# Result stores waited for in the next program, own banks per tile in the last one, and another order of fetches and weights

### What does the change do?

Sample program: the loads of tile rows and of weights alternate and the wait on `loads` in SyncE's list is gone; `poolw` gets a semaphore of its own, waited for just before its use, so `loads` counts six; the split of blocks 3, 4 and 5 moves one place forward each on both engines. Attention: SyncE's fetch order is 8, 9, 4, 10, 5, 6, 7, 11, with the cache loads after block 10 and the raw w_out blocks after block 7 as before. The ring `res` lies in memory that outlives the program, so its stores are waited for in the last program instead: by SyncE before it reads the results, and by GpSimd before it zeroes `ys`, which lies on the ring. Last program: turned rows, split rows and merged rows have a bank or buffer per tile; the lists of all engines are put in another order.

```diff
-        n_loads, n_setup = 7, 9
+        n_loads, n_setup = 6, 9
...
+            rows_in(0)
             weights(0)
+            rows_in(1)
             weights(1)
-            sp.wait_ge(loads, n_loads * 16)
+            rows_in(2)
             weights(2)
             weights(3)
...
                 turn(2)
+                pe.wait_ge(poolw_in, 16)
...
                 weights_high(2)
+                weights_high(3)
...
-                weights_high(3)
+                weights_high(4)
...
-                weights_high(4)
                 weights_high(5)
...
                 weights_low(2)
+                weights_low(3)
...
-                weights_low(3)
+                weights_low(4)
...
-                weights_low(4)
+                weights_low(5)
...
-                weights_low(5)
```

```diff
-            for b in [blocks[n] for n in (4, 8, 5, 9, 6, 10, 7, 11)]:
+            for b in [blocks[n] for n in (8, 9, 4, 10, 5, 6, 7, 11)]:
...
-                if b.t in (5, 7):
-                    ahead(sp, (b.t - 5) // 2)
+                if b.t in (10, 7):
+                    ahead(sp, (10 - b.t) // 3)
...
-            for slot, sem in enumerate(stored):
-                pool.wait_ge(sem, 16 * stores(slot, len(blocks) - 1))
-
+
+        io["parts_stored"] = [(sem, 16 * stores(slot, len(blocks) - 1)) for slot, sem in enumerate(stored)]
```

In `finish`, SyncE:

```diff
+            sp.dma_start(y3, io["y_rows"][own_rows(0), :]).then_inc(y3_in, 16)
+            for sem, count in io["parts_stored"]:
+                sp.wait_ge(sem, count)
             for k in range(3):
                 sp.dma_start(stats[:, :, k, :], ...)
...
             parts(0)
-            sp.dma_start(y3, io["y_rows"][own_rows(0), :]).then_inc(y3_in, 16)
+            parts(1)
             sp.wait_ge(c_zero, 4)
             sp.dma_start(ys[0:TS, BW:], io["y_rows"][OWN:, :]).then_inc(ys_in, 16)
-            parts(1)
```

More of the change, by code:

```diff
@@ L375, in _, with rows_in @@
             load(small[:, :], io["mixer_w"].broadcast_to([P, 2 * D + BW + 2 * H]))
-            for t in range(PARTIAL):
+            def rows_in(t):
                 sp.dma_start(sums[:, t, 0:3 * BW], io["y_rows"][t * P:(t + 1) * P, :]).then_inc(y_in[t], 16)
@@ L693, in _ @@
             act.dma_start(convw[:, :, :], io["conv_w_fm"]).then_inc(loads, 16)
-            act.dma_start(poolw[:, :, :], io["pool_w"][0].rearrange("g c d -> c g d")).then_inc(loads, 16)
+            act.dma_start(poolw[:, :, :], io["pool_w"][0].rearrange("g c d -> c g d")).then_inc(poolw_in, 16)
             for state, name in ((SB, "state_delta"), (SC, "state_hgrn")):
@@ L3672, in attend_classes @@
             ("PT_ready", 2), ("o_done", 1), ("res_ready", 1), ("key_ps", 1), ("key_rows", 1))}
-        stored, keys_out = [semaphore(f"stored{n}") for n in range(RING)], semaphore("keys_out")
+        keys_out = semaphore("keys_out")
+        stored = io["out_rows"].stored
         def need(eng, name, b, k=None):
@@ L4003, in finish @@
         top, wgt, dens, den = sb("top", [P, 2, NT, H]), sb("wgt", [P, NT, 3, H]), sb("dens", [P, NT, 3, H]), sb("den", [P, 2, NT, H])
-        yA = [sb(f"yA{n}", [P, BW]) for n in range(2)]
-        ys, xs, finalw_s = rows.spare[0:RQ, CACHE_W:CACHE_W + DM], sb("xs", [P, QUARTER]), sb("finalw_s", [P, QUARTER])
+        ys, xs, finalw_s = rows.spare[0:RQ, 0:DM], sb("xs", [P, QUARTER]), sb("finalw_s", [P, QUARTER])
         rstd = sb("rstd", [P, NT + 1, 3])
@@ L4011, in finish @@
         kT = sb("kT", [P, 2, KW])
+        yA = [rows.spare[:, DM:DM + BW], sb("yA1", [P, BW]),
+              *(kT[:, 0, t * SPAN_S:t * SPAN_S + BW] for t in (1, 2))]
         sc = sb("sc", [GROUPS, SPAN_S])
@@ L4095, in own_products @@
                     weights, at = (rows.parts, k - LATE_K) if k >= LATE_K else (late_parts, k)
-                    last = split_products(nc, pj[half][:, :], [t[:, k, :] for t in yT[n % 2]], weights, at,
+                    last = split_products(nc, pj[half][:, :], [t[:, k, :] for t in yT[n]], weights, at,
                                           slice(512 * half, 512 * half + 512),
@@ L4137, in _ @@
                 last.then_inc(tr_ps, 1)
+            pe.wait_ge(qbd_ready, 4)
+            pe.wait_ge(c_zero, 1)
+            pe.wait_ge(tr_read, KSETS)
+            for half in range(2):
+                for g in range(SPANS_S):
+                    last = mm(s_ps[of_group(g), :], qbd[:, half].rearrange("p h i -> p (h i)"),
+                              kT[:, half, g * SPAN_S:(g + 1) * SPAN_S], start=(half == 0), stop=(half == 1))
+            last.then_inc(s_done, 1)
             pe.wait_ge(y3_in, 16)
@@ L4144, in _ @@
                 last.then_inc(y3_ps, 1)
-            pe.wait_ge(qbd_ready, 4)
-            pe.wait_ge(c_zero, 4)
-            pe.wait_ge(tr_read, KSETS)
-            for half in range(2):
-                for g in range(SPANS_S):
-                    last = mm(s_ps[of_group(g), :], qbd[:, half].rearrange("p h i -> p (h i)"),
-                              kT[:, half, g * SPAN_S:(g + 1) * SPAN_S], start=(half == 0), stop=(half == 1))
-            last.then_inc(s_done, 1)
             pe.wait_ge(ys_in, 16)
@@ L4200, in _ @@
                 own_products(0, half, 0, 1)
+            turn_attended(2)
+            for half in range(2):
+                own_products(1, half, 0, 1)
+            turn_attended(3)
             sample_products(*range(LATE_K, KD))
-            pe.wait_ge(as_ready, 1)
             sample_products(*range(LATE_K)).then_inc(s_prod, 1)
-            for n in range(1, NT):
-                turn_attended(n)
-                for half in range(2):
-                    own_products(n, half, 0, 1)
-                if n == 1:
-                    pe.wait_ge(sq_ready, 2)
-                    mm(o_ps[:, 2 * P:2 * P + 1], same_row, rstd[:, NT, 0:1], start=True, stop=True).then_inc(tot_ps, 1)
+            for half in range(2):
+                own_products(2, half, 0, 1)
+            pe.wait_ge(sq_ready, 3)
+            mm(o_ps[:, 2 * P:2 * P + 1], same_row, rstd[:, NT, 0:1], start=True, stop=True).then_inc(tot_ps, 1)
+            for half in range(2):
+                own_products(3, half, 0, 1)
         @block.scalar
@@ L4238, in rms, with late_high_of @@
                 do_act(rstd[:, n, 2:3], rstd[:, n, 1:2], ACT.Exp, scale=-0.5).then_inc(rstd_ready, 1)
+            def late_high_of(k):
+                act.wait_ge(raw_in, 16 * LATE_K)
+                to_sbuf(late_parts[0][:, k, :], rows.raw[k], late_high)
+            late_high_of(0)
             for n in range(KSETS):
@@ L4251, in _ @@
                 to_sbuf(yT[0][0][:, k:k + n, :], tp[half][:, 0:n * P].rearrange("p (k t) -> p k t", k=n), y3_high)
-            act.wait_ge(raw_in, 16 * LATE_K)
-            for k in range(LATE_K):
-                to_sbuf(late_parts[0][:, k, :], rows.raw[k], late_high)
             act.wait_ge(ys_ps, 1)
             to_sbuf(ysT[:, LATE_K:, :], tr[0][:, 0:(KD - LATE_K) * RQ].rearrange("p (k t) -> p k t", t=RQ), ys_ready)
+            late_high_of(1)
             act.wait_ge(neg_ready, 1)
@@ L4406, in _ @@
             tt(ys[0:TS, 0:BW], o_ps[0:TS, 0:BW], gate_s[:, :], M).then_inc(o_ready, 1)
-            scale(1)
-            merge(1)
+            merge(2)
+            attended_rest(1)
             add_total(0)
-            scale(2)
+            scale(3)
+            merge(3)
+            attended_rest(2)
+            add_total(1)
+            norm(0, 0)
+            attended_rest(3)
             dve.wait_ge(xs_in, 16 * 2 * (P // RQ))
@@ L4439, in _ @@
             store(0)
+            store(1)
             pool.wait_ge(outs_ready, 1)
@@ L4443, in _ @@
                     .then_inc(out_s, 16)
-            for n in range(1, NT):
+            for n in range(2, NT):
                 store(n)
```

118 lines of the change are left out of this document (65 added, 53 removed).

### What does the profiler show before the change?

The page is one execution under the profiler, slowest core; times in us unless marked ns, Lnnn a source line. Parts: engine busy times, 40 slices in busy tenths (PEclk is TensorE's granted clock), DMA queues, the critical chain, the costliest instruction groups (busy, mean ns, idle before and its releaser), DMA issues. The chain is left out here.

```text
span 1376.7 us, 46092 instructions; the slowest of 8 cores (1355.5 to 1376.7 us)
## 1 busy us (share of the span) xinstructions
PE 1194.8 (87%) x20819; PEld 1040.0 (76%) x20819; DVE 601.6 (44%) x1339; ACT 463.4 (34%) x986; POOL 280.3 (20%) x296
## 2 busy tenths in 40 slices
PE   3799999889999999999999999799785583899784
PEld 2688888879999999999999996677675563667553
DVE  3754455455355353453552410424147232637344
ACT  3643342533443334334433211412253100606321
POOL 0242144033131241231312100000032120200201
PEclk9899999999999999999999999889875555589888
DMA  8612102111202102112021123730000012724531
GB/s 214 165 38 63 34 34 64 56 42 33 62 20 79 49 34 79 39 43 70 12 79 49 37 79 111 213 118 4 7 2 6 4 48 55 263 97 127 168 93 62
DMA packets 76432, 98.05 MB, mean 71 GB/s; under 512 B 12755, under 2 KB 64185, under 8 KB 76102
## 3 DMA queue, kind: packets, MB, share of 16 engines
q1 hardware_dynamic: 72656, 89.72, 22.4%
q0 software_dynamic: 2272, 5.02, 1.0%
q10 hardware_dynamic: 1310, 0.37, 0.1%
HBM read 80.17 MB, written 15.48 MB: 69 GB/s over the span
## 5 line engine op out<-in xcount | busy, mean ns | idle before, releaser
L1657 PE MATMUL p_pj<-p_x_high,p_w_high 128*128 128x256 f32 x672 | 202.6, 301 | 23.9 <-DVE p_w_low L2054 23.4
L1657 PE MATMUL p_pj<-p_w_high,p_x_high 128*128 128x264 f32 (+3 forms) x704 | 220.2, 313 | 1.5 <-DVE p_w_low L2054 1.4
L1657 PE MATMUL p_pj<-p_w_low,p_x_high 128*128 128x264 f32 (+3 forms) x704 | 203.2, 289 | 0.0
L1657 PE MATMUL p_pj<-p_w_high,p_x_low 128*128 128x264 f32 (+3 forms) x704 | 202.8, 288 | 0.0
L1657 PE MATMUL p_pj<-p_x_high,p_w_low 128*128 128x256 f32 x672 | 190.6, 284 | 0.0
L1657 PE MATMUL p_pj<-p_x_low,p_w_high 128*128 128x256 f32 x672 | 190.5, 283 | 0.0
L1657 PEld LDWEIGHTS p_pj<-p_x_high,p_w_high 128*128 128x128 f32 x672 | 128.6, 191 | 27.5 <-issue 23.7
L1657 PEld LDWEIGHTS p_pj<-p_w_high,p_x_high 128*128 128x128 f32 (+1 forms) x704 | 132.3, 188 | 10.7 <-issue 1.2
L1657 PEld LDWEIGHTS p_pj<-p_w_low,p_x_high 128*128 128x128 f32 (+1 forms) x704 | 132.6, 188 | 3.4
L1657 PEld LDWEIGHTS p_pj<-p_w_high,p_x_low 128*128 128x128 f32 (+1 forms) x704 | 132.6, 188 | 2.8 <-issue 0.2
L1657 PEld LDWEIGHTS p_pj<-p_x_low,p_w_high 128*128 128x128 f32 x672 | 129.0, 192 | 0.6
(11 more groups left out here) (631 smaller groups left out, 2388.6 us busy)
## 6 DMA issues: line engine op xcount, KB each, us to landing
p_x_raw<-in_x_fm SPq DMA_DIRECT2D x32, 512.0 KB, 5.9
p_x_rows<-in_x_rows SPq DMA_DIRECT2D x16, 1024.0 KB
work<-in_w_in SPq DMA_DIRECT2D x8, 1024.0 KB, 10.9
work<-in_w_in SPq DMA_DIRECT2D x12, 512.0 KB, 7.7
att_rows<-p_rows SPq DMA_DIRECT2D x20, 256.0 KB, 2.2
wo<-in_w_out SPq DMA_DIRECT2D x6, 512.0 KB, 8.6
c_kT<-att_rows SPq DMA_DIRECT2D x10, 256.0 KB, 4.7
work<-in_x_fm SPq DMA_DIRECT2D x2, 1024.0 KB, 9.9
```

Source lines behind the costliest of these rows:

```text
L1657: last = mm(out, lhs[a], rhs[b], start=start and n == 0, stop=stop and n == 2)
```

### How fast was the old version?

| | |
|---|---|
| median of 3 runs | 1371.72 us (1371.66 to 1376.44) |
| profiled execution, its own time | 1378.59 us |
| its span, slowest core (4) | 1376.7 us |
| spans of the eight cores | 1355.5 to 1376.7 us |
| sample program on core 4 | about 1161 to 1240 us |
| attention program on core 4 | about 1241 to 1306 us |
| last program on core 4 | 1310.6 us to the end |

### Did it help?

The edit saved 0.79% of the run time.

| | before | changed | |
|---|---|---|---|
| median, us | 1371.72 | 1362.64 | 9 runs each |
| lowest, us | 1370.11 | 1357.22 | |
| ratio of changed to before | | 0.9921 | 95% interval 0.9898 to 0.9944 |
| a second set of the same kernel | 1374.87 | 1364.12 | ratio 0.9915, interval 0.9875 to 0.9955 |

The change makes the kernel 0.8% faster: 10.8 us by the first ratio, 11.7 by the second (the ratios are of means; the two medians lie 9.1 us apart). The prediction had 18.2. One run of the first set and a few of the later ones, in which a die had a lower clock throughout, are left out of the ratios.

A forecast was written before the change was run, and what follows sets the result against it. The tail was taken as handovers with TensorE idle, with DMA waits in sample and attention. Gains of 10.4 (last program), 1.3 (between), 3.0 (attention) and 3.5 (sample) sum to 18.2: 1353.5 us from 1371.7, own range 1348 to 1359, wider 1344 to 1363.

The forecast's parts named there:

- the tail of the last program: From the sample's projection to the last store issue: 31.1 us become 20.3, three waits (7.9 us together) covered.
- the load wait: Sample program's start: without `poolw` it falls to the next load, 1.3 us gained.
- the last landing: End of the last program: stores issued just before the last one delay its landing, 0.8 us lost.
- between the programs: Attention to last program: GpSimd's wait for the stores goes, its drain stays at 2.02 us; 1.3 us gained.
- the front of the last program: Ahead of the tail: the 1.9 us wait goes, products of blocks 2 and 3 move; 0.4 us gained.
- what is late next is TensorE's own sum of work: Last program's front: after the 1.9 us wait goes, TensorE's own work sets the time; 0.4 us taken.
- ScalarE, whose key copies set the time of their use, hides that: Last program's front: SyncE's reads of the statistics, one issue later, cost nothing.
- 6.3 - 2.3 - 1.0: Attention: block 6's wait and slow products gone (6.3), new block 5 wait (2.3), result stores (1.0); 3.0 us gained.
- the projection of the sample program: TensorE's 2.72 us wait for weight block 3 goes; 2.2 us gained.
- What is late next are the normalised q and k: Sample projection: these set the time once the 2.72 us wait goes, leaving 2.2 us of gain.
- clock 0: Sample projection's slow stretch after the wait: gain from a higher clock taken as 0, of up to 6.3 us.
- Only the last program gains: Rival, chance 0.19: DMA traffic sets sample and attention, the stall moves to block 5; 11.7 us gained, 1360.

The follow-up runs named there:

- v_front: Changed kernel with VectorE doing the sample scores' bias and maximum ahead of merge(0) and scale(1) in the last program; ratio to before 0.9937.
- v_keys: v_front plus ScalarE's exponential of the merge weights behind its sixth key copy, not its fourth; ratio to before 0.9910.
- v_ring: v_cache_first plus a sixth result buffer, block 5 having one of its own; ratio to before 0.9919.
- v_cache_first: Changed kernel with attention's cache loads issued right behind the fetches of blocks 8 and 9; ratio to before 0.9922.
- v_all: v_cache_first and v_front together, plus the second tile's norm ahead of the third's residual at the end; ratio to before 0.9909.
- s_qk: Changed kernel with VectorE's split of weight block 4 in the sample program moved behind the normalised q and k; ratio to before 0.9941.

### Why was the prediction right and where it was wrong?

**The number.** The median of the first set, 1362.64 us, lies outside the forecast's own range (1348 to 1359) and 0.4 us inside the wider one (1344 to 1363), which takes in most of the rivals; the second set's, 1364.12, lies outside both. That the first is inside is luck. The gain of 10.8 to 11.7 us is some 60% of the 18.2, and nearly all of it is one of the seven terms.

**Right: the tail of the last program.** 20.3 us were forecast; core 4 took 20.1, the other cores 19.8. Each of the three waits went, as the sum had it. In all 104 core traces of the changed kernel and the twelve others not one product of tiles 1 to 3 ran at the lower clock, where before 6 to 20 did. Taking the clock's 2.4 us as a consequence of the waits, and giving the cover of each handover by name, was the right way to count.

The Trainium skill, "TensorE: Matmul & The Clock Gate", section "A second HAM failure mode: psum-queue depth-cycling", tells of a kernel whose clock oscillated with small idle times between groups of matmuls and a cycle through PSUM banks. This did not turn up in the tail, where the turns now use four banks: 1.00 throughout.

**Right: the load wait and the last landing,** 1.3 and 0.8 us as forecast. **Right in the sum only: between the programs,** 1.2 us for 1.3. The drain was to stay at 2.02 us and to begin 1.3 us earlier, counted from the end of the last issue; it took 2.98 and began 2.2 us earlier. The two misses cancel, which is luck.

**Wrong: the front of the last program**, predicted to gain 0.4 and losing 2.9. The step that failed is "what is late next is TensorE's own sum of work". It looked at TensorE's list and not at VectorE's. Before, the products of blocks 2 and 3 stood between the scores and the maximum; the change took this cover away and at the same time put merge(0) and scale(1) of VectorE ahead of the scores' bias. Together that is a wait of 2.1 us on four of eight cores (0.7 or less on the others, whose scores ran longer), and 6 to 8 products of the front at the lower clock, on the mean, where there was none. Of the 2.6 us that the front is longer in the first execution, these products are 1.3 and longer waits 0.5; the rest is in smaller matmuls, with the turn of tile 1 (0.2), which stood in the tail before. v_front shows the cause of about half of the loss by giving 1.5 us back. The step on the statistics failed too: "ScalarE, whose key copies set the time of their use, hides that". It is the other way round, as v_keys shows: ScalarE waited for the statistics with the last key copies behind it, and the scores began up to 2 us late.

**Wrong: attention**, 3.0 us predicted, 0.7 measured. The mechanism was right: block 5 waits and block 6 doesn't. Two terms of 6.3 - 2.3 - 1.0 were mis-sized. The 6.3 took core 4's old wait of 4.74 us, where the mean over the cores of the three kernels with the old order is 3.9; and the new wait, taken as 2.3, is 2.56 on core 4 but 3.4 on the mean of the seven kernels with the new order (2.5 to 4.5 by kernel). So the waits themselves gave back half a microsecond. And the 1.6 us that were to come back from the clock did not: a wait of this size is still there, and the clock of the stage is 0.92 on the mean of the cores, where it was 0.91. The cache loads began 15.9 us into core 4's attention, as had been worked out (attention starts at 1241.1 in the trace before and at 1243.0 in this one), but took 12.1 us and not 10.9: there are 20 of them now, not 19, since the change loads one table by itself. So the second fetch of block 5 was issued 0.8 us later than forecast. The clock's share comes only where there is no wait: v_ring has 61.1 less 55.0.

The prediction had set the rule of the Trainium skill, "DMA: Bandwidth & Descriptors", section "Issuing engines are not separate DMA queues", against the move. The traces agree with it: with the cache loads of SyncE ahead of them, GpSimd's stores came late enough to hold VectorE in v_cache_first (1.9 us) and v_all. What decided was less the sum of the traffic than when it was sent.

**Wrong: the projection of the sample program**, 2.2 us predicted, 0.5 measured. "What is late next are the normalised q and k" was right, and its price, taken as 0.5 us, was 1.58. s_qk shows why: the split of block 4 had been moved in front of them. On cores with the higher clock the order is 1.6 us faster (45.5 against 47.1 us); the longest low stretches, which only the new order shows, take most of that away on the mean. The term "clock 0" was right on the average and hid a spread of 15 us. Since 0.5 us is within the spread from kernel to kernel, what is shown here is the wait (2.72 to 1.58 us) and not the gain.

**The rivals.** "Only the last program gains", 11.7 us and 1360, is by its sum nearer to what was measured than the forecast, and its reason holds in part: attention's wait moved to block 5. But it is not what happened, since the sample part gave 1.8 and the last program less than it assumed.

### What carries over to other kernels?

Before a step is moved behind another on one engine, read what it covered there, and then read the lists of the engines that feed the new neighbour; a wait hides in the order of the *other* engine. When SyncE loads through a ring of buffers, put traffic that needs no ring in the time in which the ring is full. Where a few per cent are in question, cut the traces into stages, core by core: the stages told the edits worth 1.5 us and more apart in one profile each, while the times of five to twelve runs did not.

### What did the runs show of the hardware?

- The same instructions in the same execution ran at 1.00 on one core and 0.50 on another, with TensorE equally busy (14.13 of 15 us on both), in a stretch that lasted 38 us or more on the slow one. The low stretches come in few forms (8, 13, 31, 40 or 63 low matmuls of 108 make up most of the traces), and the same form turns up on different cores, dies and chips.
- The same store of 132 KB issued by GpSimd landed after 4.0 us on one core and after 7.9 on another of the same execution (v_all), while cache loads used the queues. With five buffers for results that difference was a wait of up to 3.5 us of TensorE.
- The drain at the end of a GpSimd program took 2.98 us without the wait for its stores ahead of it and 2.02 with it. What it covers is not settled: no run changed the number of stores.
- Where the clock fell in the first 25 us of the sample program's projection, it did so 0.0 to 1.6 us behind the end of TensorE's longest wait there (1.2 to 2.7 us), and the place moved with the wait. Whether it fell is open: 27 of 64 traces with the new order show it, 5 of 8 with the wait shortened to 1.24 us, 8 of 8 with it shortened to 1.18 and moved, 3 of 8 with it left alone and one unit moved behind it. No run had a projection without a wait of over 1 us there.
